# Attention of a two-layer encoder in units of two heads, on one core

**Profile.** How to read it: one execution, slowest core, us unless ns; L and a number is a source line. 1 busy time by engine, 2 the same in 40 slices (tenths; PEclk the granted TensorE clock), 3 DMA queues, 4 the chain that set the end, 5 groups by cost and what they waited for, 6 DMA issues and landing times.

```text
span 1649.0 us, 22128 instructions
## 1 busy us (share of the span) xinstructions
PE 1601.8 (97%) x8329; PEld 1341.0 (81%) x8329; DVE 1261.8 (77%) x1061; ACT 1045.6 (63%) x927; POOL 115.7 (7%) x127
## 2 busy tenths in 40 slices
PE   6999999999999998999999999999999999999997
PEld 5888789999788877888788788788788788788876
DVE  4965685554576567888888888888888888888887
ACT  4455653333445565677777877777777777777774
POOL 5402000100230001400000000000000000000100
PEclk8999999999999999999999999999999999999999
DMA  9545356755463339799999999999999999999980
GB/s 288 197 127 106 116 169 211 268 185 181 153 202 119 99 95 388 265 392 395 374 376 368 372 376 367 372 378 358 382 374 354 387 372 355 388 371 358 397 342 28
DMA packets 226464, 470.37 MB, mean 285 GB/s; under 512 B 9024, under 2 KB 62816, under 8 KB 226400
## 3 DMA queue, kind: packets, MB, share of 16 engines
q1 hardware_dynamic: 222816, 458.29, 77.5%
q0 software_dynamic: 2176, 6.29, 1.6%
q10 hardware_dynamic: 1408, 4.92, 0.8%
HBM read 462.66 MB, written 11.01 MB: 287 GB/s over the span
## 4 chain that ended last, share of the span: by engine, by line
PE 86%; DVE 5%; ACT 4%; issue 2%; DMA 1%; POOL 1%; SPq 0%; ACTq 0%; DVEq 0%; POOLq 0%
PE bank L1354 27%; PE bank L1355 26%; PE bank L1356 26%; ACT w_hi L409 3%; DVE w_slot_lo L416 3%; PE bank L1390 2%; PE bank L1376 2%; PE bank L1639 1%; DMA w_slot<-in_w_in 1%; PE bank L1405 1%; ACT L916 0%; ACT L409 0%; PE bank L1600 0%; PE bank L1590 0%; DVE x_sb L1276 0%
## 5 line engine op out<-in xcount | busy, mean ns | idle before, releaser
L416 DVE TENSOR_TENSOR w_slot_lo<-w_slot,w_hi 128x2048 fp32r<-128x2048 f32 (+1 forms) x429 | 971.9, 2275 | 227.5 <-ACT w_hi L409 226.0
L409 ACT CAST w_hi<-w_slot 128x2048 fp32r<-128x2048 f32 x429 | 815.8, 1905 | 296.7 <-PE bank L1356 284.0
L1354 PE MATMUL bank<-w_hi,a_lo 128*128 128x512 f32 x1208 | 482.7, 400 | 15.4 <-DVE w_slot_lo L416 8.9
L1355 PE MATMUL bank<-w_slot_lo,a_lo 128*128 128x512 f32 x1208 | 476.9, 395 | 0.0
L1356 PE MATMUL bank<-w_hi,a_lo 128*128 128x512 f32 x1208 | 474.4, 393 | 0.0
L1354 PEld LDWEIGHTS bank<-w_hi,a_lo 128*128 128x128 f32 x1208 | 228.7, 189 | 73.9 <-DVE w_slot_lo L416 17.6
L1356 PEld LDWEIGHTS bank<-w_hi,a_lo 128*128 128x128 f32 x1208 | 228.2, 189 | 51.2
L1355 PEld LDWEIGHTS bank<-w_slot_lo,a_lo 128*128 128x128 f32 x1208 | 228.7, 189 | 46.0
L1354 PE MATMUL bank<-w_hi,b_lo 128*128 128x512 f32 x448 | 176.9, 395 | 0.4 <-DVE b_lo L1264 0.4
L1355 PE MATMUL bank<-w_slot_lo,b_lo 128*128 128x512 f32 x448 | 175.8, 392 | 0.0
L1356 PE MATMUL bank<-w_hi,b_lo 128*128 128x512 f32 x448 | 175.1, 391 | 0.0
(11 more groups left out here) (174 smaller groups left out, 1281.9 us busy)
## 6 DMA issues: line engine op xcount, KB each, us to landing
w_slot<-in_moe_w_gu SPq DMA_DIRECT2D x224, 1024.0 KB, 6.0
w_slot<-in_moe_w_down SPq DMA_DIRECT2D x112, 1024.0 KB, 5.3
w_slot<-in_w_in SPq DMA_DIRECT2D x44, 1024.0 KB, 5.1
w_slot<-in_ffn_w_gu SPq DMA_DIRECT2D x22, 1024.0 KB, 5.1
w_slot<-in_ffn_w_down SPq DMA_DIRECT2D x11, 1024.0 KB, 5.0
w_slot<-in_w_out SPq DMA_DIRECT2D x8, 1024.0 KB, 5.1
w_slot<-in_w_branch SPq DMA_DIRECT2D x8, 768.0 KB, 4.5
picked_rows<-in_constants ACTq DMA_DIRECT2D x4, 1024.0 KB, 7.4
```

The source lines that it names most:

```text
L409: nc.scalar.copy(hi_slot[n % HI_RING][:, 0:WIDTH[n]], raw[:, 0:WIDTH[n]]).then_inc(hi_ready, 1)
L416: eng.tensor_tensor(lo, raw, hi, ALU.subtract).then_inc(lo_ready, 1)
L1354: nc.tensor.matmul(place, lhs[0], rhs[0], start=first, stop=False)
L1355: nc.tensor.matmul(place, lhs[0], rhs[1], start=False, stop=False)
```

**Starting point.**

| | us |
|---|---|
| median of 3 runs | 1648.65 |
| lowest, highest | 1646.23, 1650.49 |
| the profiled execution | 1650.78 |
| its span, first to last instruction | 1649.0 |
| attention loop of layer 0 in it | 102.4 |
| attention loop of layer 1 in it | 102.4 |

**Computes.**

```python
h = rms_norm(x, norm_gains[layer, 0])
proj = h @ w_in[layer]                     # q, k, v of 16 + 12 heads, and 3 x 1024 gates
oa = neighbourhood_attention(qa, ka, va, na_rpb[layer])   # 4 heads, bias and column mask
ob = gqa_attention(qb, kb, vb)                            # 6 query heads on 2 key heads
oc = dilated_attention(qc, kc, vc)                        # 2 heads, 3 groups of scores each
...
merged = gt[:, :, 0] * ya + gt[:, :, 1] * yb + gt[:, :, 2] * yc   # y_i = o_i @ w_branch
x = x + merged @ w_out[layer]
h2 = rms_norm(x, norm_gains[layer, 1])
x = x + swiglu(...)            # layer 0
x = x + moe_swiglu(...)        # layer 1
```

**Modification.** The loop runs over six duos of two heads instead of twelve units. The two heads of a duo sit in partitions 0 to 63 and 64 to 127 of the same tiles of `qkT`. Scores are issued for head 0 and head 1 in turn (rows 0 to 63, rows 64 to 127), each head in a PSUM bank of its own; values are issued in turn into partitions 0 to 63 and 64 to 127 of one bank. The softmax is worked in place in one area `soft_area`, whose places rotate by duo, so that exponentials overwrite the masked scores. Transposed probabilities and their rope tables share `probT_rope`. The gate blocks are dealt out 6, 4, 2, 2, 2, 2, 2. V of the first duo comes in two pieces, with two transposes and a gate block between. Two banks (3 and 2) take turns for V.

```diff
-GATE_CHUNKS = [3, 3, 2, 2, 2] + [1] * (NU + 1 - 5)
+GATE_CHUNKS = [6, 4] + [2] * (NV + 1 - 2)
...
+        def score_bank(d, e):
+            return bank[2 * (d % 2) + e] if DUOS[d][0] == 0 else bank[e]
+        def pv_bank(v):
+            return bank[3 - v % 2]
+        def soft(u):
+            v, e = divmod(u, 2)
+            n = len(UNITS[u][0]) * SEQ
+            base = e * BLOCKS * n if v == 0 else v % 3 * 4 * SEQ + e * BLOCKS * n
+            return soft_area[:, base:base + BLOCKS * n].rearrange("p (b k) -> p b k", b=BLOCKS)
+        def probT_of(v, g, e):
+            return probT[:, (g if v == 0 else v) % 2, e]
+        def prob_bank(v, k):
+            return bank[(6, 7, 2)[k % 3]] if v == 0 else bank[6 + k]
X+                for v in range(NV + 1):
+                    outs = [i // 2 for i in GATE_AT[v] if i % 2]
+                    if v == 1:
+                        probT_out(layer, 0, range(4))
+                    elif v:
+                        probT_out(layer, v - 1, range(2))
+                    split.dense(used(layer, "gate", outs[-1]) + 1)
+                    if v == 0:
+                        gate_out(layer, outs.pop(0))
+                    if v == 1:
+                        gate_out(layer, outs.pop(0))
+                        probT_out(layer, 0, range(4, 6))
+                    if v < NV:
+                        exponents(layer, 2 * v)
+                        exponents(layer, 2 * v + 1)
...
+                    if v:
+                        oT_hi_part(layer, v - 1)
+                    for p in outs:
+                        gate_out(layer, p)
```

The loop on DVE:

```diff
-                for u in range(NU + 1):
-                    if u < NU:
-                        masked_scores(layer, u)
-                        if len(GATE_AT[u]) > 1:
-                            split.dense(used(layer, "gate", GATE_AT[u][-1] // 2) + 1)
-                        normalise(layer, u)
...
+                for v in range(NV + 1):
+                    after = used(layer, "gate", GATE_AT[v][-1] // 2) + 1
+                    if v < NV:
+                        masked_scores(layer, v)
+                    split.dense(after)
+                    if v < NV:
+                        normalise(layer, 2 * v)
+                        normalise(layer, 2 * v + 1)
+                    if v:
+                        oT_lo_part(layer, v - 1)
```

Scores, values and the loop on PE:

```diff
+            def scores(layer, v):
+                for g, (qc, kc, _) in enumerate(UNITS[2 * v][0]):
+                    d = DUOS.index((v, g))
+                    if v > 0 and UNITS[2 * v - 2][3] == "B":
+                        pe.wait_ge(exp_done, NU * layer + 2 * v)
+                    elif d >= 2:
+                        pe.wait_ge(score_masked, MASKED * layer + (2 if d == 2 else 2 * d))
                     for b in range(BLOCKS):
+                        for e in range(2):
+                            rows = slice(e * HEAD, (e + 1) * HEAD)
+                            last = nc.tensor.matmul(score_bank(d, e)[:, b * SEQ:(b + 1) * SEQ], qkT[rows, qc, b * P:(b + 1) * P],
+                                                    qkT[rows, kc, :], start=True, stop=True)
...
+            def values(layer, v, groups):
+                for g in groups:
+                    pe.wait_ge(probT_ready, NS * layer + first_tile(v) + 2 * g + 2)
...
+                    for kc in range(2):
+                        for e in range(2):
+                            rows, _ = o_place(2 * v + e)
+                            vcol = UNITS[2 * v + e][1][g]
+                            last = nc.tensor.matmul(pv_bank(v)[rows, 0:SEQ], v_sb[:, kc, vcol:vcol + HEAD],
+                                                    probT_of(v, g, e)[:, kc, :], start=g == 0 and kc == 0, stop=end and kc == 1)
...
+                for v in range(NV + 1):
+                    todo = list(GATE_AT[v])
+                    if v:
+                        prob_transposes(layer, v - 1, range(4) if v == 1 else range(2))
+                    if v < NV:
+                        scores(layer, v)
+                    gates(todo.pop(0))
+                    if v == 1:
+                        values(layer, 0, (0,))
+                        prob_transposes(layer, 0, range(4, 6))
+                        gates(todo.pop(0))
+                        values(layer, 0, (1, 2))
+                    elif v:
+                        values(layer, v - 1, (0,))
+                    for i in todo:
+                        gates(i)
```

More of the change, by code:

```diff
@@ L111 @@
 NU = len(UNITS)
-SCORE_TILES = [(u, g) for u, unit in enumerate(UNITS) for g in range(len(unit[0]))]
-NS = len(SCORE_TILES)
-MASKED_TILES = [i for i, (u, g) in enumerate(SCORE_TILES) if UNITS[u][3] != "B"]
+NV = NU // 2
+DUOS = [(v, g) for v in range(NV) for g in range(len(UNITS[2 * v][0]))]
+ND_DUOS = len(DUOS)
+NS = 2 * ND_DUOS
+MASKED = 2 * len([v for v, _ in DUOS if UNITS[2 * v][3] != "B"])
 QKT_PAIRS = QK_HEADS // 4
@@ L122 @@
 EARLY_PAIRS = 2
[L124 to L125 removed]
+GATE_CHUNKS = [6, 4] + [2] * (NV + 1 - 2)
+GATE_AT = [range(2 * EARLY_PAIRS + sum(GATE_CHUNKS[:v]), 2 * EARLY_PAIRS + sum(GATE_CHUNKS[:v + 1])) for v in range(NV + 1)]
 def dense_tiles():
@@ L804, in oT_hi_part, with probT_out @@
[L804 to L808, removed]
+            def probT_out(layer, v, part):
+                for k in part:
+                    g, e = tiles_of(v)[k]
+                    act.wait_ge(probT_done, NS * layer + first_tile(v) + k + 1)
+                    if v == 0 and g == 2:
+                        act.wait_ge(first_pv_done, layer + 1)
+                    elif v or layer:
+                        act.wait_ge(pv_done, NV * layer + (v - 1 if v >= 2 else v))
+                    nc.scalar.copy(probT_of(v, g, e).rearrange("p c t -> p (c t)"),
+                                   prob_bank(v, k)[:, :]).then_inc(probT_ready, 1)
@@ L810, in sigmoid, with oT_hi_part @@
+            def oT_hi_part(layer, v):
+                act.wait_ge(pv_done, NV * layer + v + 1)
+                places = [o_place(2 * v + e) for e in range(2)]
+                if places[0][1] == places[1][1]:
+                    places = [(slice(0, P), places[0][1])]
+                for rows, chunk in places:
+                    last = nc.scalar.copy(oT[0][rows, chunk, :], pv_bank(v)[rows, 0:SEQ])
+                last.then_inc(oT_hi_ready, 1)
             def sigmoid(layer, m):
@@ L1052, in masked_scores @@
                         last.then_inc(score_masked, 1)
[L1053 to L1061, removed]
+                masked = MASKED * layer + first_tile(v) + len(tiles_of(v))
+                for e in range(2):
+                    dve.wait_ge(score_masked, masked - 1 + e)
+                    nc.vector.tensor_reduce(nmax[:, 2 * v + e, :], soft(2 * v + e), AX_X, ALU.max, negate=True)\
+                        .then_inc(max_ready, 1)
             def normalise(layer, u):
-                n = len(UNITS[u][0]) * SEQ
                 dve.wait_ge(exp_done, NU * layer + u + 1)
@@ L1389, in scores @@
                     for b in range(BLOCKS):
-                        last = nc.tensor.matmul(bank[s % 3][:, b * SEQ:(b + 1) * SEQ], qkT[rows, qc, b * P:(b + 1) * P],
-                                                qkT[rows, kc, :], start=True, stop=True)
+                        for e in range(2):
+                            rows = slice(e * HEAD, (e + 1) * HEAD)
+                            last = nc.tensor.matmul(score_bank(d, e)[:, b * SEQ:(b + 1) * SEQ], qkT[rows, qc, b * P:(b + 1) * P],
+                                                    qkT[rows, kc, :], start=True, stop=True)
@@ L1392, in scores, with prob_transposes @@
                     last.then_inc(score_done, 1)
[L1394 to L1401 removed]
+            def prob_transposes(layer, v, part):
+                for k in part:
+                    g, e = tiles_of(v)[k]
+                    pe.wait_ge(prob_ready, NU * layer + 2 * v + e + 1)
+                    if v == 0 and k >= 3:
+                        pe.wait_ge(probT_ready, NS * layer + k - 2)
+                    elif v and k == 0:
+                        pe.wait_ge(probT_ready, NS * layer + first_tile(v))
```

169 lines of the change are left out of this document (63 added, 106 removed).

**Forecast.** PE's own work was taken to set the end of both attention loops. Terms 5.7 + 5.6 + 1.8 + 0.7 + 0.25 - 1.9 gave 12.1 us a layer, 24 in both, hence a median of 1625, range 1618 to 1643.

**After the run.** New time over old: 0.983, so faster.

The changed kernel takes **1619.8 us** (median of 4 runs, 1619.0 to 1626.5) against 1649.0 in the same comparison: a ratio of 0.983 with an interval of 0.981 to 0.985, 29 us less. The prediction was 1625, with a range of 1618 to 1643; its rival of full overlap said 1619.

What follows compares the result with a forecast made beforehand.

Steps and rivals of the forecast that it cites:

- rival of full overlap: Scores and values of a duo: two heads side by side cost what one costs, 4 x 0.216 a group; chance 0.13.
- The formula for a section: PE's attention sections: 0.216 us a matmul, plus 0.19 for entering and leaving scores, 0.145 for values.
- The price of an overlapping group: Scores and values of a duo's group: 5 x 0.216, n matmuls taking n/2 + 1 steps; forecast's chance 0.52.
- Gate tile 3: First duo: its low part stands behind two heads' masks and maxima on DVE, leaving PE 1.9 us idle a layer.
- bank's wait: First duo's scores: the third group waits for two masks to free a bank, PE going on at 2.87 instead of 2.04.
- late copies: First duo's second piece of values: ACT's two probability copies stand behind a gate copy; 0.55 wait.
- The sum by terms: Gains a layer: S (scores) 5.7, V (values) 5.6, T (transposes) 1.8, G (gate blocks) 0.7; 12.1 with the other terms.
- the end: Loop's end: a gate block now stands last, so idle before the gate copy falls from 1.07 to 0.8; gain 0.25.
- The cover of the steady step: Steady step of 9.5 us: DVE ends the second normalisation 8.9 after it began; cover thin but whole.
- No overlap: Scores and values of both heads don't overlap at all; gain 3.0 a layer, 1643 us; chance 0.12.
- one kind alone overlaps: Only rows (scores) or only columns (values) overlap; 4.8 a layer lost, 1634 us; chance 0.13.
- A drain at each change of half: Scores and values: the array drains whenever the half changes, adding 21.5 over 128 changes, 1664 us; chance 0.10.

Runs made afterwards that it cites:

- same-half kernel: Changed kernel with both heads of a duo in the same half of the array for scores and values; 1645.5 us, ratio to before 0.997.
- run of head by head: Changed kernel with a group's four hardware matmuls of head 0 before the four of head 1, in scores and values; 1621.1 us, ratio 0.982.
- run with the heads far apart: Kernel with waits removed except at the loop's end; first duo's head 0 matmuls ahead of head 1's, 12 in scores, 8 in values' second piece; 1623.5 us.
- kernel with all four waits treated: Changed kernel without PE's waits for gate tile 3, the third group's bank, the late probability copies and the loop's last gate copy; 1616.9 us, ratio 0.979.

**Why the prediction was right, and where not.**

- **What bounds it**: right. PE's sections set the loop, and what was taken from them came out at the loop's end. The stretch behind kept its length, 41.96 for 41.99.
- **The formula for a section** held: S and V of the same-half kernel are 1.92 and 1.87, as 0.19 + 8 x 0.216 and 0.145 + 8 x 0.216.
- **The price of an overlapping group failed**: 5 steps were taken, 4 were measured. The step that failed is "if starts keep this order", that is, that starts are in program order also across the halves. The run of head by head showed that they are not, and the run with the heads far apart that a matmul further than four ahead holds the other half back. This is 14 x 0.216 = 3.0 us a layer, 6.0 in all. The loops gained 31.1 for the 24.2 forecast, 6.9 more. That 1619.8 lies only 5 from 1625 is in part luck, since the median shows 29.2 of the 31.1. The argument against full overlap (two hardware matmuls of one head use one half) was true and irrelevant.
- **Gate tile 3**: the mechanism and the place were right, the size not: 1.09 idle, or 1.4 by the length of PE's section (18.73, and 17.37 when the low part comes first), for 1.9. PE went on 10.70 us after the start of the first scores and not 11.75, and PE itself was there earlier, since its scores took 3.59 and not 4.04. Most of DVE's part is in the eight masks of groups two and three, which took 2.66 us and not 3.3:

```profile
92.91 1.29 DVE L1101 SCALAR_TENSOR_TENSOR soft_area<-bank,attn_cst 128x512 f32<-128x512 f32 x2
94.11 2.74 DVE L1094 SCALAR_TENSOR_TENSOR soft_area<-bank,attn_cst 128x256 f32<-128x256 f32 x8
96.77 3.40 DVE L1107 TENSOR_REDUCE neg_max<-soft_area 128x2 f32<-128x1536 f32 x2
```

  The row of before from which 1.65 for four was taken had a wait for scores inside it, with 0.52 from start to start there. Unbroken, a mask starts every 0.33, though its own row is 0.41. The bank's wait was right in size, 0.80 by the length of the section (3.59 against 2.79; 0.53 idle) for 0.83, because both sides of it came some 0.3 earlier than forecast: the two masks (1.20 for 1.46, begun 0.2 earlier) and PE's own arrival. The late copies were 0.77 by length (2.74 against 1.97; 0.64 idle) for 0.55.
- **The sum by terms**, for a layer, forecast and measured by the lengths of sections: S 5.7 and 7.2 (16.09 less 8.91), V 5.6 and 6.7, T 1.8 and 1.8, tile 3 -1.9 and -1.4, the end 0.25 and 0.3, G 0.7 and 0.85 (60.32 less the 59.47 of the kernel with all four waits treated). They add up to the loop's 15.5.
- **The cover of the steady step** was thin and whole: there was no wait for a normalisation from the third step on, with a step of 9.08 instead of 9.5 us (160.88 less 151.80, starts of two sections of transposes). The granted clock of the loops was 1.00, so it did not fall around the wait for tile 3.
- **The rivals**: full overlap, given 0.13, is what happened. No overlap was put at 1643 and its kernel took 1645.5, loops at 99.0 for the 99.4 expected. That one kind alone overlaps is ruled out by the sums of S and V in the run with one half. A drain at each change of half does not show: the pairs inside a section follow each other every 0.216 us, as one head's matmuls did, and a section of eight is at most 0.02 us longer than one head's four. (The prediction priced this rival with 128 changes, which is the number of matmuls; inside sections the halves change 102 times, and it should have stood at 1660 and not 1664.)

**What to carry to other kernels.**

Matmuls that contract over 64 rows, or fill 64 partitions of the output, are worth pairing across the halves of the array wherever PE sets the end: here a pair cost what one did, in plain float32, for rows with a bank each and for columns in one bank. The two need not be written in strict turn, but in float32 no more than two matmuls of the program (four of the hardware's) apart. After such a gain look for the engine queues that were written for the slower PE: here a low part behind two heads' masks, a bank that waited for two of them, copies behind a gate copy and a high part behind another took 4.4 us a layer, about a third of what the overlap brought.

**What the runs showed of the hardware that was not expected.**

- PE starts matmuls out of program order across the halves, within a distance of four hardware matmuls (head by head 1.07 us for 8, and 4.62 and 2.79 for 24 and 16 with the heads far apart).
- A wait costs more than its idle row: removing rows of 1.09, 0.53, 0.64 and 0.67 us shortened the loop by 1.35, 0.80, 0.77 and 0.81, so some 0.1 to 0.3 us go beside the row. That PE pays again for entering a section after each wait would explain it, but is not shown.
- DVE's masks overlap when none waits: 0.33 us from start to start where one lasts 0.41.
